# Two more ring places for expert weights, and prompt score units cut to 384 of 512 positions

## The edit

The ring gets two more places, used by expert blocks alone. Place 6 is the first 4096 columns of `big`, and place 7 lies over the constants that aren't needed in the expert stage; these are read from HBM again (2 MB) once the first layer's last user of place 7 is done. The expert loads now wait until the engines have met, and layer 1 takes the places in another order, with that of `w_out` last. The tokens' sums move to `mT`, and the first half-sum is copied there in place of being added to zeros; the buffers of the expert stage move within `big`; `hid` is made in place. The path for a crowded expert (not taken with these inputs) follows in the same way. The prompt's units leave out the 128 x 128 scores of the first query block against the second key block. Some semaphores are merged, and one matmul of the windows' values takes all 128 rows.

```diff
-RING = 6
+RING, EXPERT_RING = 6, 8
-MOE_SLOTS = ((4, 1, 3, 2, 5, 0), (0, 1, 2, 3, 4, 5))
+MOE_SLOTS = ((7, 6, 4, 1, 3, 2, 5, 0), (7, 6, 2, 3, 5, 0, 4, 1))
...
-    out["cap_a"] = cap(mult(q - k)).reshape(128, -1)
-    out["cap_c"] = cap((k < q).astype(int)).reshape(128, -1)
+    for name, c in (("cap_a", cap(mult(q - k))), ("cap_c", cap((k < q).astype(int)))):
+        out[name] = np.concatenate([c[:, 0, 0:128], c[:, 1]], axis=1)
...
+LASTING = ("two_parts", "before", "iota", "rev")
+NLASTING = sum(CONST[n].shape[1] for n in EARLY + LASTING)
+NCONST = NLASTING + 4096
...
+        ring += [big[:, 0:4096], cst[:, NLASTING:NCONST]]
...
         class moe:
-            y = L3(0, 8, T)
+            y = mT
...
-            sums = mT_[:, 0:1024]
+            sums = big[:, 15760:16784]
...
-            order += [("moe", l, q, MOE_SLOTS[l][q % RING], used, 6 * NE * l + q // 2 * 4) for q in range(3 * NE)]
+            order += [("moe", l, q, MOE_SLOTS[l][q % EXPERT_RING], used, 6 * NE * l + q // 2 * 4) for q in range(3 * NE)]
...
                 sp.wait_ge(late_outputs, LATE_OUTS * (l + 1))
+                sp.wait_ge(met, 4 * (l + 1))
                 for it in range(GROUPS):
                     for pair in range(3 * GE // 2):
                         load_pair(l, it, pair)
+                if l + 1 < DEPTH:
+                    sp.wait_ge(used, order[place_of["moe", l, 3 * NE - EXPERT_RING + MOE_SLOTS[l].index(7)]][5] + 4)
+                    sp.dma_start(cst[:, NLASTING:NCONST], consts[:, NLASTING:NCONST]).then_inc(cond_full, 16)
...
-                for qb in range(2):
-                    i = mm(PS[:, 1, 256 * qb:256 * qb + 256], q[r, h // 2, 128 * qb:128 * qb + 128], kP[r, at, :], start=True, stop=True)
+                for qb, part in enumerate(unit.parts):
+                    i = mm(PS[:, 1, part], q[r, h // 2, 128 * qb:128 * qb + 128], kP[r, at, 0:128 * qb + 128], start=True, stop=True)
...
-                for kb in range(2):
-                    for qb in range(2):
-                        o = 256 * kb + 128 * qb
-                        i = tr(PS[:, 2, o:o + 128], unit.s[:, 256 * qb + 128 * kb:256 * qb + 128 * kb + 128])
+                for o in (0, 128, 256):
+                    i = tr(PS[:, 2, o:o + 128], unit.s[:, o:o + 128])
...
-                    i = mm(PS[64 * (h % 2):64 * (h % 2) + 64, 2, 0:256], v[:, kb, 64 * h:64 * h + 64], unit.pT[:, 256 * kb:256 * kb + 256],
-                           start=(kb == 0), stop=(kb == 1))
+                    i = mm(PS[64 * (h % 2):64 * (h % 2) + 64, 2, 128 * kb:256], v[:, kb, 64 * h:64 * h + 64], unit.pT[:, 256 * kb:256 + 128 * kb],
+                           start=(kb == 0), stop=(kb == 1), skip_group_check=True)
...
-                f(M.silu[:, 0, :], PS[:, 0, :], ACT.Silu).then_inc(m["gate_act"], 1)
+                f(M.hid[:, 0, :], PS[:, 0, :], ACT.Silu).then_inc(m["gate_act"], 1)
...
-                dve.wait_ge(first_full, 48)
+                dve.wait_ge(*((cond_full, 33) if l else (first_full, 48)))
...
-                c(V.memset(moe.y, 0.0))
...
                 for d in range(8):
                     dve.wait_ge(m["back_mm"], 8 * E + d + 1)
-                    tt(moe.y[:, d, :], moe.y[:, d, :], PS[:, 6 + d % 2, 0:T], A_).then_inc(m["back_added"], 1)
+                    if E % HALF:
+                        i = tt(moe.y[:, d, :], moe.y[:, d, :], PS[:, 6 + d % 2, 0:T], A_)
+                    else:
+                        i = V.tensor_copy(moe.y[:, d, :], PS[:, 6 + d % 2, 0:T])
+                    i.then_inc(m["back_added"], 1)
```

More of the change, by code:

```diff
@@ L287, in trunk @@
         class unit:
-            s, t, pT = rv[:, 0:512], rt[:, 0:512], rt[:, 0:512]
-            s3, t3 = (x.rearrange("p (q n) -> p q n", q=2) for x in (s, t))
+            s, t, pT = rv[:, 0:384], rt[:, 0:384], rt[:, 0:384]
+            parts = (slice(0, 128), slice(128, 384))
             mx = sm[:, 24:26]
@@ L350, in trunk @@
-        ring_half = [ctx.enter_context(nc.semaphore(f"ring_half{i}")) for i in range(RING)]
+            of_member = big[:, 5324:5388]
+            htok = L3(5392, 3, 1024)
+            member = L3(8464, 3, MEMBERS)
+            spread = L3(8848, 2, MEMBERS)
+            pick = big[:, 9104:9360]
+            wpick = big[:, 9360:9616]
+            hsel = L3(9616, 8, GE * SLOTS)
+            rows = big[:, 11664:12688]
+            outs = L3(12688, 2, 1024)
+            hid = L3(14736, 2, FE)
+            sums = big[:, 15760:16784]
@@ new lines, in trunk @@
+            back = rt[:, 0:T]
+            gT = big[:, 12688:13008]
+            logT = big[:, 13008:13328]
+            above = v4(big, 14736, 3, 8, 16)
+            sooner = L3(15120, 8, 8)
+            sel = L3(16784, 3, 36)
+            L = L3(16892, 3, 36)
+            tmp = L3(17000, 3, 8)
+            km = big[:, 17024:17027]
+            gmax = big[:, 17027:17030]
+            ghot = L3(17030, 3, 4)
+            gx = L3(17042, 3, 4)
+            e8 = L3(17054, 3, 8)
+            m1 = big[:, 17078:17081]
@@ L351, in trunk @@
+            h1 = L3(17084, 3, 8)
+            gp = big[:, 17108:17111]
+        class dense:
+            gT = moe.gT
+            gm = big[:, 13008:13328]
+            gb = big[:, 13328:13648]
+            e = L3(13648, 2, T)
+            y = L3(14288, 8, T)
+            a = L3(5392, 4 * GE, T)
+        ring_full = [ctx.enter_context(nc.semaphore(f"ring_full{i}")) for i in range(EXPERT_RING)]
+        ring_half = [ctx.enter_context(nc.semaphore(f"ring_half{i}")) for i in range(EXPERT_RING)]
         used = ctx.enter_context(nc.semaphore("used"))
@@ L487, in trunk, with expert_block @@
             fill[kind, l, j] = (slot, fills[slot][halves[0]])
-        MOE_AT = [[fill["moe", l, q][1] - 1 for q in range(RING)] for l in range(DEPTH)]
+        MOE_AT = [[fill["moe", l, q][1] for q in range(EXPERT_RING)] for l in range(DEPTH)]
+        def expert_block(l, g, q):
+            n = 3 * GE * g + q
+            return MOE_SLOTS[l][n % EXPERT_RING], MOE_AT[l][n % EXPERT_RING] + n // EXPERT_RING
         def freed(n, half=1):
@@ L542, in load_pair @@
                         src = w[l, it * GE + u]
-                        sp.wait_ge(*freed(n, half))
+                        if prior[n] is not None:
+                            sp.wait_ge(*freed(n, half))
                         ks = slice(src.shape[1] // 2 * half, src.shape[1] // 2 * (half + 1))
@@ L1202, in pairwise @@
                             pe.wait_ge(m["gathered_kept"], 2 * G + 1 + k // 4)
-                        for x in range(2):
-                            q = at[2 * pair + x]
+                        blocks = [expert_block(l, g, at[2 * pair + x]) for x in range(2)]
+                        for slot, count in blocks:
                             if k == 0:
-                                half_full(MOE_SLOTS[l][q % RING], MOE_AT[l][q % RING] + g * ROUNDS + q // RING + 1)
+                                half_full(slot, count)
                             if k == steps // 2:
-                                full(MOE_SLOTS[l][q % RING], MOE_AT[l][q % RING] + g * ROUNDS + q // RING + 1)
+                                full(slot, count)
                         for half in range(halves):
                             for x in range(2):
-                                w = ring3(MOE_SLOTS[l][at[2 * pair + x] % RING], steps)[:, k, half * 512:half * 512 + 512]
+                                w = ring3(blocks[x][0], steps)[:, k, half * 512:half * 512 + 512]
                                 i = mm(PS[SLOTS * x:SLOTS * x + SLOTS, out_bank + half, :], stationary(k, x), w,
@@ L1279, in group, with dense_group, block @@
                 down(1)
-            def dense_group(l, it):
+            def dense_group(l, it, odd):
                 M = moe
+                def block(q):
+                    slot, count = expert_block(l, odd, q)
+                    return slot, it * (2 * 3 * GE // EXPERT_RING) + count
                 for u in range(GE):
@@ L1287, in dense_group @@
                         pe.wait_ge(dsem["gate_copied"], u)
-                    mm(PS[:, 4, 0:T], ones[0:32, :], M.gm[0:32, :], start=True, stop=True).then_inc(dsem["gate_mm"], 1)
+                    mm(PS[:, 4, 0:T], ones[0:32, :], dense.gm[0:32, :], start=True, stop=True).then_inc(dsem["gate_mm"], 1)
                     for q in (GATE_AT[u], UP_AT[u]):
-                        full(MOE_SLOTS[l][q % RING], it * ROUNDS + MOE_AT[l][q % RING] + q // RING + 1)
+                        full(*block(q))
                     for f in range(4):
@@ L1331, in _ @@
                     barrier(pe)
-                    with pe.Fori(0, NE // 4) as it:
-                        dense_group(l, it)
-                        barrier(pe)
+                    with pe.Fori(0, GROUPS // 2) as it:
+                        for odd in range(2):
+                            dense_group(l, it, odd)
+                            barrier(pe)
                     for n, count in SPARSE.items():
@@ L1513, in unit_exp @@
```

(46 more changed lines are left out.)

120 lines of the change are left out of this document (44 added, 76 removed).

## The program it belongs to

```python
def block(x, c, pos, p, cache):
    ...
    h = rmsnorm(x, p['g_norm1']) * (1.0 + scale1) + shift1
    mixed, new_state = token_mixing(h, pos, p, cache)
    x = x + gate1 * mixed
    h = rmsnorm(x, p['g_norm2']) * (1.0 + scale2) + shift2
    x = x + gate2 * hier_moe(h, ...)
    return x, new_state

def hier_moe(h, ...):     # 1 of 4 groups, then 2 of its 8 experts for each token
    ...
    def expert_ffn(args):
        xb, e = args      # w_gate[e], w_up[e]: 1024 x 512, w_down[e]: 512 x 1024
        return (jax.nn.silu(xb @ w_gate[e]) * (xb @ w_up[e])) @ w_down[e]

def stick_breaking(q, k, v, q_pos0, bias):      # heads of C
    z = jnp.einsum('bqhd,bkhd->bhqk', q, k).astype(jnp.float32) * (q.shape[-1] ** -0.5)
    z = z + bias.astype(jnp.float32)[None, :, None, None]
    strict = jnp.arange(k.shape[1])[None, :] < qpos[:, None]
    log_keep = jnp.where(strict, jax.nn.log_sigmoid(-z), 0.0)
    after = lax.cumsum(log_keep, axis=3, reverse=True) - log_keep
    a = jnp.where(strict, jnp.exp(jax.nn.log_sigmoid(z) + after), 0.0)
    return jnp.einsum('bhqk,bkhd->bqhd', a.astype(v.dtype), v)
```

## Baseline

| what | value |
|---|---|
| time, median of 3 runs | 1717.47 us (1714.52 to 1720.33) |
| the profiled execution: its time, its span | 1721.02 us, 1719.2 us |
| TensorE: matmul busy, weight loads busy | 1596.4 us (93%), 782.7 us (46%) |
| VectorE, ScalarE, GpSimd busy | 519.3 us, 358.3 us, 33.6 us |
| HBM read and written, mean rate | 602.05 MB, 5.81 MB, 354 GB/s |
| mean granted clock of TensorE | 0.988 of full speed |
| chain that ended last | PE 70%, DMA 18%, DVE 7%, ACT 2% |
| expert matmuls (L1212) | 3072, 683.6 us busy |

### Profiler output for the unedited kernel

One profiled execution on the slowest core, in us unless ns is written; L12 is line 12 of the kernel. 1 busy time (PEld: TensorE's weight loads), 2 busy tenths in 40 slices (PEclk: granted clock), 3 DMA queues, 4 the chain that ended last, 5 costly groups with the idle time before them and its releaser, 6 DMA issues.

```text
span 1719.2 us, 24054 instructions
## 1 busy us (share of the span) xinstructions
PE 1596.4 (93%) x9956; PEld 782.7 (46%) x9956; DVE 519.3 (30%) x1191; ACT 358.3 (21%) x709; POOL 33.6 (2%) x54
## 2 busy tenths in 40 slices
PE   4999898999999999999899998989999999999986
PEld 3776555564333333333267664545433333333322
DVE  1353767650001010011044646765200100100113
ACT  2121344331111111011032115433211011011101
POOL 2000100010000000000000000001000000000000
PEclk8999999999999999999999999999899999999999
DMA  9984699888999999999997549992799999999993
GB/s 389 417 308 149 227 345 384 315 330 343 419 419 419 420 419 420 419 420 420 370 372 268 214 175 331 386 356 92 283 421 420 420 420 420 419 420 420 419 420 156
DMA packets 113237, 609.54 MB, mean 355 GB/s; under 512 B 13025, under 2 KB 15202, under 8 KB 51938
## 3 DMA queue, kind: packets, MB, share of 16 engines
q1 hardware_dynamic: 110418, 595.77, 86.6%
q0 software_dynamic: 2704, 12.14, 1.8%
HBM read 602.05 MB, written 5.81 MB: 354 GB/s over the span
## 4 chain that ended last, share of the span: by engine, by line
PE 70%; DMA 18%; DVE 7%; ACT 2%; issue 2%; POOL 0%; SPq 0%; DVEq 0%; ACTq 0%; POOLq 0%
PE PS L1212 27%; DMA ring<-in_w_gate 13%; PE PS L711 10%; PE PS L1143 3%; PE PS L1159 3%; DMA ring<-in_w_down 3%; PE PS L612 3%; PE PS L988 2%; PE PS L1079 2%; PE PS L657 2%; PE PS L1183 2%; PE PS L1151 2%; DVE big L1698 2%; PE PS L912 1%; PE PS L1054 1%
## 5 line engine op out<-in xcount | busy, mean ns | idle before, releaser
L1212 PE MATMUL PS<-ring,big 128*64 128x512 f32 x3072 | 683.6, 595 | 37.8 <-DMA ring<-in_w_gate 24.2
L1212 PEld LDWEIGHTS PS<-ring,big 128*64 128x64 f32 x3072 | 220.3, 137 | 465.3 <-issue 462.9
L1355 ACT ACTIVATE big<-PS 128x1024 f32<-128x1024 f32 (+5 forms) x226 | 133.0, 612 | 761.6 <-PE PS L1212 357.6
L711 PE MATMUL PS<-mT,ring 128*128 128x320 f32 x768 | 218.2, 436 | 0.1
L1698 DVE TENSOR_TENSOR big<-big,PS 128x320 f32<-128x320 f32 (+3 forms) x92 | 49.9, 548 | 405.7 <-PE PS L1212 355.2
L711 PEld LDWEIGHTS PS<-mT,ring 128*128 128x128 f32 x768 | 142.9, 191 | 57.9 <-issue 2.9
L2239 DVE COPY mT<-PS 128x512 f32<-128x512 f32 x16 | 11.1, 692 | 225.6 <-PE PS L1159 225.6
L612 PE MATMUL PS<-cst,big 128*128 128x128 f32 (+2 forms) x384 | 67.2, 289 | 0.7 <-DVE big L1698 0.3
L1351 ACT ACTIVATE big<-PS 128x512 f32<-128x512 f32 x32 | 19.1, 597 | 225.0 <-PE PS L1212 225.0
L612 PEld LDWEIGHTS PS<-cst,big 128*128 128x128 f32 (+2 forms) x384 | 42.8, 142 | 50.7 <-issue 46.9
L657 PE MATMUL PS<-ring,cT 128*32 128x128 f32 x1536 | 50.4, 287 | 16.6 <-DMA ring<-in_w_ada 15.6
(11 more groups left out here) (305 smaller groups left out, 1327.2 us busy)
## 6 DMA issues: line engine op xcount, KB each, us to landing
ring<-in_w_gate SPq DMA_DIRECT2D x128, 1024.0 KB, 20.8
ring<-in_w_up SPq DMA_DIRECT2D x128, 1024.0 KB, 23.1
ring<-in_w_down SPq DMA_DIRECT2D x128, 1024.0 KB, 21.1
ring<-in_pool_kv SPq DMA_DIRECT2D x256, 256.0 KB, 7.0
ring<-in_w_ada SPq DMA_DIRECT2D x48, 1024.0 KB, 14.7
big<-in_windows SPq DMA_DIRECT2D x16, 2432.0 KB, 11.4
ring<-in_w_in SPq DMA_DIRECT2D x24, 1024.0 KB, 5.8
big<-in_w_side SPq DMA_DIRECT2D x16, 256.0 KB, 13.1
```

Source lines behind the costliest of these rows:

```text
L711: i = mm(PS[:, c % 2, 0:T], in_block(j)[:, k, m * 128:(m + 1) * 128], mT[:, k, :], start=(k == 0), stop=(k == 7))
L1212: i = mm(PS[SLOTS * x:SLOTS * x + SLOTS, out_bank + half, :], stationary(k, x), w, start=(k == 0), stop=(k == steps - 1))
L1355: return nc.scalar.activation(out, in_, ACT.Copy)
```

## A guess before measuring

The prediction took weight loads at some 420 GB/s to bound the expert stages; from 1717.5 us it took 18.5 us for the two places and 5 us for the shorter units, giving 1694 us, range 1685 to 1706.

## Timing with the edit

Change in run time: -1.4%.

| | before | changed |
|---|---|---|
| time, median | 1716.36 us (4 runs, 1714.52 to 1720.33) | 1693.18 us (4 runs, 1691.08 to 1695.36) |
| ratio to before | | 0.9864, 95% interval 0.9848 to 0.9880 |
| span of the profiled execution | 1719.2 us | 1693.5 us |
| chain that ended last: DMA's share | 18% | 8% |
| HBM read | 602.05 MB | 604.04 MB |

The kernel is 23.2 us faster by the medians; the two profiled executions lie 25.7 us apart. These are lines of the page of the changed kernel: the span, the DMA rate in slices of 42 us, the traffic, and the chain that ended last.

What follows compares the result with a forecast made beforehand.

Steps and rivals of the forecast that it cites:

- What bounds the stage: Both expert stages: loads run without a gap at some 420 GB/s; bytes landed before the first place is freed set the end.
- Its size: Expert stages: two more places take 4.19 MB, 10.0 us; layer 1 gains 10 us, layer 0 8 to 10, together 18.5 us.
- The second load of the constants: Reload of 2.1 MB, or 5 us, falling where loads otherwise wait for layer 0's last blocks to be used; counted at nothing.
- about half is kept: 5 us: Attention steps: shorter units save about 0.6 us in each of 16, 9.6 us; many wait for DMA, so 5 us remains.
- the longest such wait, 2.82 us: Attention steps: TensorE waits for DMA in many of them in any case, up to 2.82 us.
- The share of each place: Expert stages: the two further places together take 4.19 MB ahead of each stage, 10.0 us at 420 GB/s.
- The other side: Expert stages: both places stay empty until the start, constants delay layer 1's first weights by 5 us: 1722 us; no separate chance.

## Afterwards

### Why the prediction was right in its total and in its main cause, and where it missed

The main cause of the measured 23 us is that 4.2 MB more of the experts' weights have landed in SBUF before each layer's expert stage starts freeing places: 10.0 us at 420 GB/s, twice. With the two more places alone, and the prompt's units as they were, the kernel took 1691.73 us against 1715.56 us of before, the whole gain. With one of the two places taken away again from the changed kernel it took 1707.97 us, 14.8 us more, where 3.15 MB less in each layer make 15.0 us. Only the units' part of the change, alone, took 1712.54 us, a ratio of 0.9991 whose interval (0.9974 to 1.0008) includes no change at all.

**What bounds the stage.** The prediction said that an expert stage runs at 420 GB/s from its first freed place to its last block, so that its end moves by the bytes that came ahead. This held. The queue moved 188.76 MB in layer 1's stage before and 184.56 MB after, 4.20 MB less, 10.0 us at 420 GB/s, and the stage took 466.55 us before and 456.56 us after. In layer 0, up to the same step near the stage's end, it moved 185.67 and 181.49 MB, 4.18 MB less. The rival, that starting the loads earlier is itself worth time, is out for layer 1, the only one where the order changed: with six places and the new order in layer 1 the loads started earlier, the stage still took 466.5 us, and the kernel was unchanged (ratio 0.9994, interval 0.9978 to 1.0010).

**Its size.** 10 us were forecast for layer 1 and 8 to 10 for layer 0, 18.5 us together. The two stages are 10.0 and 8.6 us shorter in the trace, 18.6 us. That layer 1 agrees to 0.1 us is in part luck: the changed kernel stood 1.32 us within that layer's first expert matmuls, and a kernel without this stall took 455.0 us; with six places the same 188.76 MB took 466.55 us in one kernel and 465.1 us in another. Layer 0 could have had some 2 us more. TensorE stood 2.59 us ahead of its first expert matmul, its clock then fell to half for a moment, and the first 64 records of matmuls took 15.46 us in place of 13.94. With the places alone neither happened, and the stages were 10.5 and 11.6 us shorter than before. The bytes account for 20.0 of these 22.1 us.

**The second load of the constants.** It was counted at nothing. The trace shows 0.5 us of wait for a projection's block behind it, where 0.1 us stood before.

**Where it missed: "about half is kept: 5 us" of the units' saving.** The prediction took 0.6 us less of TensorE's work in each of 16 steps, and half of it as kept. The work was sized about right: 0.53 us a step, 8.5 us in all, with the units alone. What is kept was not: in that kernel TensorE's wait at the products with the side weights grew from 5.0 to 9.6 us in layer 0's steps and from 5.2 to 8.5 us in layer 1's, 7.9 us together. The prediction called the longest such wait, 2.82 us, one for DMA; its row says "issue", which names no releaser. The program waits there for the load of the side weights, so a wait for DMA is likely, and not shown. As timed, the 5 us lie outside the interval of the units alone (4.5 us faster to 1.4 us slower), and beside the places nothing can be measured: 1693.18 us with the shorter units, 1691.73 us without. In the trace of the changed kernel the stretches that hold the attention steps are 2.7 and 1.8 us shorter, which looks like a hit, and isn't shown to be one. A kernel identical to before up to layer 0's meeting reached its output projection 2.7 us earlier too, at 341.31 us against 344.04 us, and the four traces of kernels that are alike up to there with the shorter units have it between 337.72 and 341.36 us.

**What filled the sum instead.** By the medians the places alone are worth 23.8 us, not 18.5; by the interval 18.9 to 26.6 us, which holds the 20.0 us of the bytes. So 5 us too many for the units and about as much too few for the places cancelled, and that the sum came within 1 us of the measured time is in part luck. The change's small edits (the first half-sum copied in place of added to zeros, merged semaphores, one matmul for all 128 rows) are in each kernel with more than six places; no run has them alone. With seven places and these edits the kernel was 7.6 us faster than before, of which the bytes account for 5.0.

The trace pair shows 5.2 us in a stretch that the prediction didn't name, layer 1's output stage. There the granted clock fell to half (1.2 of 2.4 GHz) in the trace of before, and 12 records of matmuls that gather the experts' token rows took 10.33 us; after, they took 5.93 us. The runs don't show that as a saving of the change. The fall was weaker (7.58 us) with only the order of the loads changed, and absent with only the units changed, which touches neither places nor this stage. And the clock differs between executions of one kernel: over 14 executions of before its mean went from 0.988 in the longest (1721.05 us) to 0.993 in the shortest (1710.33 us), and the profiled one had 0.988. So a part of the 5.2 us may belong to this one execution; the runs don't show how much. The Trainium skill, "TensorE: Matmul & The Clock Gate", Part 1, says that the number of matmuls at half clock at a kernel's start varies from run to run of the same kernel. These runs show such a variation for the mean over the whole kernel; where in an execution the falls lie, only one trace of each kernel shows.

**The share of each place.** The forecast took 2.1 MB for each place. That holds for two together, not for one. With seven places the kernel took 1707.97 us, 14.8 us more than with eight and 7.6 us less than before, and only 1.05 MB more than with six had come ahead of layer 1's stage. The loads go in order, half by half over a pair of blocks, so a half that must wait for a place holds back a half that has one. Issued block by block, the same seven places took in 2.10 MB ahead and the kernel 1703.31 us. But the stages in that trace were only 0.8 and 0.3 us shorter, where 2.5 us each were expected: in layer 1 the loads started again 1.5 us later, and the last sums came 1.0 us later behind the last load. The two kernels are 4.7 us apart by their medians and 2.9 us by their ratios to before; how much of it is due to the bytes stays open.

**The other side.** The feared case, places left empty until the stage and 5 us lost to the constants, didn't come. All eight were full at about 392 us in layer 0 and 1210 us in layer 1, ahead of the first expert matmuls at 396 and 1217 us.

### What to carry to other kernels

Where a stage runs at the rate that the DMA engines hold without a gap, and they stand idle ahead of it with all buffers full, more buffer is worth its bytes over that rate, once for each stage, as 4.2 MB at 420 GB/s were here; look for memory that is dead just then. Count the bytes in the order in which the loads are issued, with the first one that must wait as the end of the count: an odd place in a ring that is filled in pairs can bring half of itself. Before an engine's saving is added to the sum, look for the wait at which it will be given back, and check that the same stretch doesn't vary as much between runs of equal code. Before a few us between two traces are given to a change, compare the granted clock in them.

### What the runs showed of the hardware that was not expected

- In two of the eight kernels, the changed one and that with half of the untaken branch removed, TensorE stood 2.59 and 2.40 us ahead of layer 0's first expert matmul with nothing in the profile to wait for. It was busy 2.47 of 5 us there in the changed kernel, and the granted clock of the next 5 us was 0.66. With the places alone it was busy 3.45 of 5 us, and the clock stayed at 1.00. The first two rows are of the changed kernel, the last two of the places alone; the third figure from the end is the granted clock:

```profile
390.00:395.00 5.00, 2.47 (x12) 1.84 (x10) 0.85 (x2) 3.33 (x3) 0.00 (x0) 1.00 0.46 175
395.00:400.00 5.00, 3.87 (x12) 1.44 (x14) 0.00 (x0) 0.00 (x1) 0.00 (x0) 0.66 0.01 3
```

```profile
390.00:395.00 5.00, 3.45 (x17) 2.72 (x18) 0.85 (x2) 2.56 (x3) 0.00 (x0) 1.00 0.47 192
395.00:400.00 5.00, 5.00 (x26) 1.86 (x24) 0.00 (x0) 0.77 (x1) 0.00 (x0) 1.00 0.22 33
```

- A fall of the clock in layer 1's output stage, longer in one trace, shorter in another and absent in a third, made the same matmuls take 10.33, 7.58 or 5.93 us in three kernels with six places, 4.4 us between the ends, about a fifth of the effect under study.
- Executions of one kernel differ in their mean granted clock, and the time goes with it: 0.988 at 1721.05 us and 0.993 at 1710.33 us, the ends of 14 executions of the kernel before.
